# Residual transposed unnormed, with the norm's factors applied behind the projections

## What was changed

Five things change. (1) TensorE transposes `h` itself, half of it already inside the last projection of the block before. (2) The gains are kept as columns (`gcol`) and multiplied in where the transposed tiles are split, now one tile of 256 tokens at a time. (3) The inverse root is taken after the split, and applied behind the products: for q, k and the dense gate through a row `rstd_bc`, which TensorE makes from a diagonal; for v and the dense down product as a scale per token. VectorE, not ScalarE, keeps q and k. (4) In the last block the root's steps are put between the steps of the routing, ScalarE writes `hn` for the gather, and gathered tokens are scaled and split in four pieces per bank. The router's weights are loaded and split earlier. (5) TensorE multiplies constants in the first wait, in the routing and behind the first gather (`keep_warm`).

```diff
+            def x_hi_tiles(n, tiles):
+                for k in tiles:
                     c[s_xT].step()
                     act.wait_ge(s_xT, c[s_xT].now())
-                    nc.scalar.activation(
-                        x_hi[:, 2 * b:2 * b + 2].rearrange("p k t -> p (k t)"), bank[b][:, :],
-                        ACT.Copy).then_inc(s_xhi, c[s_xhi].step())
+                    nc.scalar.activation(x_hi[:, k], x_bank(n, k), ACT.Copy,
+                                         scale=gain_column(n, k)).then_inc(s_xhi, c[s_xhi].step())
...
+            act.wait_ge(s_gcolT, 1)
+            nc.scalar.activation(gcol[:, :], bank[3][:, 0:4 * KT], ACT.Copy).then_inc(s_gcol, 1)
+            act.wait_ge(s_gcol, 1)
+            x_hi_tiles(0, range(KT))
+            ahead()
...
             for t in range(TT):
                 act.wait_ge(s_x[t], 16)
                 for half in range(2):
                     ins = sum_squares(half, t)
             ins.then_inc(s_ssq, 1)
             ahead()
-            x_hi_parts()
-            ahead()
...
+            def keep_v(dst, n):
+                done.step(3)
                 act.wait_ge(s_free, done.now())
-                nc.scalar.activation(dst, bank[(done.n - SPLIT - 1) % 2][:, :], ACT.Copy,
-                                     scale=scale).then_inc(s_qkv, c[s_qkv].step())
+                act.wait_ge(s_bc, n)
+                for t in range(TT):
+                    ins = nc.scalar.activation(dst[:, t * QN:(t + 1) * QN],
+                                               bank[(done.n - SPLIT - 1) % 2][:, t * QN:(t + 1) * QN],
+                                               ACT.Copy, scale=rstd[:, t:t + 1])
+                ins.then_inc(s_v, 1)
...
+            x_hi_tiles(1, range(SK))
+            squares(1)
+            x_hi_tiles(1, range(SK, KT))
...
+            x_hi_tiles(3, range(SK))
+            squares(3)
+            x_hi_tiles(3, range(SK, KT))
             act.wait_ge(s_lgT, 1)
             nc.scalar.activation(lgT[:, :], bank[4][0:2 * NE, 0:T], ACT.Copy).then_inc(s_lgTread, 1)
+            act.wait_ge(s_nstep, 4 * ROOT_STEPS)
+            for t in range(TT):
+                nc.scalar.activation(hn[:, t], h[:, t], ACT.Copy, scale=rstd[:, t:t + 1]).then_inc(s_hn, 1)
...
+                    for kk in range(4):
+                        ins = nc.scalar.activation(g_hi[:, 4 * b + kk], bank[6 + b][:, kk * P:(kk + 1) * P], ACT.Copy,
+                                                   scale=gain_column(3, 4 * b + kk))
+                    ins.then_inc(s_ghi, c[s_ghi].step())
...
+            def rstd_diagonal():
+                for t in range(TT):
+                    ins = nc.vector.tensor_scalar(hn[:, 0, t * P:(t + 1) * P], ident[:, :], rstd[:, t:t + 1], None,
+                                                  ALU.mult)
+                ins.then_inc(s_diag, 1)
+            def keep_rstd_row(n):
+                dve.wait_ge(s_bcT, n + 1)
+                nc.vector.tensor_scalar(rstd_bc[:, :], bank[RSTD_BANK[n]][:, 0:T], 1.0, None,
+                                        ALU.mult).then_inc(s_bc, 1)
+                dve.wait_ge(s_bc, n + 1)
...
+            def x_lo_tiles(n, tiles):
+                for k in tiles:
                     c[s_xhi].step()
                     dve.wait_ge(s_xhi, c[s_xhi].now())
-                    nc.vector.tensor_tensor(x_lo[:, k].rearrange("p k t -> p (k t)"), bank[b][:, :],
-                                            x_hi[:, k].rearrange("p k t -> p (k t)").bitcast(F32),
-                                            ALU.subtract).then_inc(s_xlo, 1)
-            def add_chunk(ch, banks):
-                done.step()
+                    nc.vector.scalar_tensor_tensor(out=x_lo[:, k], in0=x_bank(n, k), scalar=gain_column(n, k),
+                                                   in1=x_hi[:, k].bitcast(F32), op0=ALU.mult,
+                                                   op1=ALU.subtract).then_inc(s_xlo, 1)
...
+            def keep_features(dst, scale):
+                done.step()
+                dve.wait_ge(s_free, done.now())
+                nc.vector.scalar_tensor_tensor(
+                    out=dst, in0=bank[(done.n - SPLIT - 1) % 2][:, :].rearrange("p (a t) -> p a t", a=2),
+                    scalar=scale, in1=rstd_bc[:, :].unsqueeze(1).to_broadcast([P, 2, T]), op0=ALU.mult,
+                    op1=ALU.mult).then_inc(s_qk, 1)
...
+            dve.wait_ge(s_gcol, 1)
+            x_lo_tiles(0, range(KT))
             ahead()
-            x_lo_parts()
             ahead()
+            make_rstd(0)
+            rstd_diagonal()
...
+                        if q == 0 and u == 0:
+                            keep_rstd_row(0)
+                        if u % 3 < 2:
+                            keep_features((a_qT, a_kT)[u % 3][:, q % 2, u // 3].rearrange("p (a t) -> p a t", a=2),
+                                          (DH ** -0.5, 1.0)[u % 3])
+                        else:
+                            done.step()
...
+            add_part(0, 0, (0, 1))
+            add_part(0, 1, (0, 1))
+            add_part(1, 0, (4, 6))
+            x_lo_tiles(1, range(2))
+            add_part(1, 1, (4, 6))
+            x_lo_tiles(1, range(2, SK))
             ahead()
+            x_lo_tiles(1, range(SK, KT))
+            make_rstd(1)
+            rstd_diagonal()
...
+            def scale_gate(j):
+                done.step(2)
+                dve.wait_ge(s_free, done.now())
+                for half in range(2):
+                    nc.vector.tensor_tensor(f_sg[:, half].rearrange("p (a t) -> p a t", a=2),
+                                            bank[4 + half][:, :].rearrange("p (a t) -> p a t", a=2),
+                                            rstd_bc[:, :].unsqueeze(1).to_broadcast([P, 2, T]),
+                                            ALU.mult).then_inc(s_gs, 1)
...
                 ins.then_inc(s_rstep, route.step())
+                if steps.n < 4 * ROOT_STEPS:
+                    root_step()
                 dve.wait_ge(s_rstep, route.now())
...
+            link(nc.vector.tensor_tensor(small["d"][:, :], small["m2"][:, :], small["m1"][:, :], ALU.subtract))
+            dve.wait_ge(s_nstep, steps.now())
+            nc.vector.tensor_tensor(small["d"][:, :], small["d"][:, :], rstd[:, :], ALU.mult).then_inc(s_diff, 1)
...
+                if k == 2 and waiting:
+                    pe.wait_ge(s_xlo, c[s_xlo].now(-2))
+                    transpose_x(waiting.pop(), 1)
...
+                        if t == 1 and kl % 2 == 0 and within is not None:
+                            transpose_x(within, 0)
...
+            def keep_warm(n, b):
+                for _ in range(n):
+                    matmul(bank[b][:, 0:P], ones[:, :], ident[:, :], start=True, stop=True)
...
+            def transpose_x(n, half):
+                if n:
+                    pe.wait_ge(s_h, 4 * (n - 1) + 2 * (half + 1))
+                for k in range(half * SK, (half + 1) * SK):
                     for t in range(TT):
-                        c[s_hn].step()
-                        pe.wait_ge(s_hn, c[s_hn].now())
-                        for k in range(half * SK, (half + 1) * SK):
-                            ins = nc.tensor.transpose(bank[k // 2][:, (k % 2) * T + t * P:(k % 2) * T + (t + 1) * P],
-                                                      hn[:, t, plain_tile(k)], ident[:, :])
-                            if t == TT - 1 and k % 2 == 1:
-                                ins.then_inc(s_xT, c[s_xT].step())
-                new_x[0] = 4
+                        ins = nc.tensor.transpose(x_bank(n, k)[:, t * P:(t + 1) * P], h[:, t, plain_tile(k)],
+                                                  ident[:, :])
+                    ins.then_inc(s_xT, c[s_xT].step())
+                if half == 0:
+                    new_x[0] = KT
+                    waiting.append(n)
...
+            def rstd_row(n):
+                pe.wait_ge(s_diag, n + 1)
+                for t in range(TT):
+                    ins = matmul(bank[RSTD_BANK[n]][:, t * P:(t + 1) * P], ones[:, :], hn[:, 0, t * P:(t + 1) * P],
+                                 start=True, stop=True)
+                ins.then_inc(s_bcT, 1)
...
+            transpose_x(0, 0)
+            pe.wait_ge(s_xlo, SK)
+            transpose_x(waiting.pop(), 1)
+            keep_warm(10, 2)
...
+            out_part(0, 1, 1, banks, x_hi, x_lo)
+            out_part(1, 1, 1, banks, x_hi, x_lo, within=1)
+            pe.wait_ge(s_h, 3)
...
+                        if kg == DOWN_GROUPS - 1 and half == 1 and t == 1:
+                            transpose_x(2, 0)
...
+            keep_warm(12, 7)
...
+            pe.wait_ge(s_hn, TT)
             gather()
+            keep_warm(5, 4)
```

More of the change, by code:

```diff
@@ L111, in trunk @@
         x_lo = place("x_lo", [P, KT, T], F32R)
-        gains = place("gains", [P, D])
+        gcol = place("gcol", [P, 4 * KT])
+        rstd_bc = place("rstd_bc", [P, T])
         ident = place("ident", [P, P])
```

(235 more changed lines are left out.)

78 lines of the change are left out of this document (29 added, 49 removed).

## What the kernel has to compute

```python
def rmsnorm(x, g):
    xf = x.astype(jnp.float32)
    y = xf * lax.rsqrt(jnp.mean(xf * xf, axis=-1, keepdims=True) + RMS_EPS)
    return (y * g.astype(jnp.float32)).astype(x.dtype)
...
    h = x
    for i in range(DEPTH):
        j = i // 2
        hn = rmsnorm(h, mix_norm[i])
        if i % N_MIXERS == 0:
            h = h + dilated_mixer(hn, dil_w_in[j], dil_w_out[j], slopes)
        else:
            h = h + stick_breaking_mixer(hn, sb_w_qkv[j], sb_w_out[j])
        hn = rmsnorm(h, ffn_norm[i])
        if i % 2 == 0:
            h = h + swiglu(hn, ffn_w_gate_up[j], ffn_w_down[j])
        else:
            h = h + moe_swiglu(hn, moe_w_router[j], moe_w_gate_up[j], moe_w_down[j])
    return rmsnorm(h, final_norm)
```

## Baseline

| what | value |
|---|---|
| time, median of 3 runs | 1787.97 us (1786.81 to 1788.47) |
| profiled execution, time | 1788.15 us |
| profiled execution, span | 1786.1 us |
| TensorE busy | 1733.1 us (97%) |
| VectorE busy | 1256.3 us (70%) |
| ScalarE busy | 1060.5 us (59%) |
| share of the chain that ended last: TensorE, VectorE, ScalarE | 95%, 2%, 1% |

### One profiled run, no edit

The page is one execution under the profiler, slowest core; times in us unless marked ns, Lnnn a source line. Parts: engine busy times, 40 slices in busy tenths (PEclk is TensorE's granted clock), DMA queues, the critical chain, the costliest instruction groups (busy, mean ns, idle before and its releaser), DMA issues.

```text
span 1786.1 us, 25142 instructions
## 1 busy us (share of the span) xinstructions
PE 1733.1 (97%) x9766; PEld 1493.2 (84%) x9766; DVE 1256.3 (70%) x984; ACT 1060.5 (59%) x925; POOL 57.6 (3%) x87
## 2 busy tenths in 40 slices
PE   7999999899999899889999999999999999999997
PEld 7999998699998888678888888888888888888885
DVE  5444454554444544578899899898888988988997
ACT  4444444444443455457677677677776776777775
POOL 1000000011110011100000000000000000000000
PEclk9999999999999999989999999999999999999998
DMA  9533432255555433259999999999999999999992
GB/s 332 182 122 119 133 125 98 71 200 178 178 189 189 148 129 113 84 204 361 342 361 360 346 353 366 343 351 348 352 362 338 362 362 342 359 361 342 353 365 93
DMA packets 255372, 460.72 MB, mean 258 GB/s; under 512 B 7104, under 2 KB 56256, under 8 KB 255312
## 3 DMA queue, kind: packets, MB, share of 16 engines
q1 hardware_dynamic: 254560, 457.21, 72.8%
q0 software_dynamic: 752, 2.65, 0.4%
HBM read 458.78 MB, written 1.05 MB: 257 GB/s over the span
## 4 chain that ended last, share of the span: by engine, by line
PE 95%; DVE 2%; ACT 1%; issue 1%; DMA 1%; DVEq 0%; SPq 0%; ACTq 0%
PE bank L1146 92%; PE bank L1516 1%; PE bank L1281 1%; PE bank L1246 1%; ACT w_hi L471 1%; DMA raw<-in_dil_w_in 1%; ACT hn L478 0%; DVE w_lo L754 0%; DVE newton L775 0%; DVE a_s L856 0%; DVE hn L791 0%; DVE nmax L861 0%; ACT a_s L529 0%; ACT a_pT L539 0%; DVE rstd L779 0%
## 5 line engine op out<-in xcount | busy, mean ns | idle before, releaser
L754 DVE TENSOR_TENSOR w_lo<-raw,w_hi 128x2048 fp32r<-128x2048 f32 x436 | 998.0, 2291 | 342.8 <-ACT w_hi L471 338.8
L471 ACT ACTIVATE w_hi<-raw 128x2048 fp32r<-128x2048 f32 x436 | 835.3, 1916 | 359.8 <-PE bank L1146 355.4
L1146 PE MATMUL bank<-w_hi,g_hi 128*128 128x512 f32 x896 | 356.9, 398 | 1.6 <-DVE g_lo L1032 1.6
L1146 PE MATMUL bank<-w_lo,g_hi 128*128 128x512 f32 x896 | 351.2, 392 | 0.0
L1146 PE MATMUL bank<-w_hi,g_lo 128*128 128x512 f32 x896 | 349.3, 390 | 0.0
L1146 PE MATMUL bank<-x_hi,w_hi 128*128 128x256 f32 x960 | 275.2, 287 | 1.8 <-DVE x_lo L800 1.8
L1146 PE MATMUL bank<-x_hi,w_lo 128*128 128x256 f32 x960 | 272.8, 284 | 0.0
L1146 PE MATMUL bank<-x_lo,w_hi 128*128 128x256 f32 x960 | 272.6, 284 | 0.0
L1146 PEld LDWEIGHTS bank<-w_lo,g_hi 128*128 128x128 f32 x896 | 168.2, 188 | 38.3
L1146 PEld LDWEIGHTS bank<-w_hi,g_hi 128*128 128x128 f32 x896 | 168.5, 188 | 35.1 <-issue 1.8
L1146 PEld LDWEIGHTS bank<-w_hi,g_lo 128*128 128x128 f32 x896 | 168.5, 188 | 35.0
(11 more groups left out here) (180 smaller groups left out, 1612.1 us busy)
## 6 DMA issues: line engine op xcount, KB each, us to landing
raw<-in_moe_w_gate_up SPq DMA_DIRECT2D x224, 1024.0 KB, 5.3
raw<-in_moe_w_down SPq DMA_DIRECT2D x112, 1024.0 KB, 5.1
raw<-in_dil_w_in SPq DMA_DIRECT2D x36, 1024.0 KB, 5.0
raw<-in_ffn_w_gate_up SPq DMA_DIRECT2D x28, 1024.0 KB, 5.1
raw<-in_ffn_w_down SPq DMA_DIRECT2D x14, 1024.0 KB, 5.0
raw<-in_sb_w_qkv SPq DMA_DIRECT2D x12, 1024.0 KB, 5.1
raw<-in_dil_w_out SPq DMA_DIRECT2D x4, 1024.0 KB, 4.9
raw<-in_sb_w_out SPq DMA_DIRECT2D x4, 1024.0 KB, 5.0
```

The lines of the kernel that those rows point to most:

```text
L471: nc.scalar.activation(w_hi[:, b], raw[:, a], ACT.Copy).then_inc(s_hi, c[s_hi].step())
L754: nc.vector.tensor_tensor(w_lo[:, b], raw[:, a], w_hi[:, b].bitcast(F32), ALU.subtract).then_inc(s_split, c[s_split].step())
L1146: return nc.tensor.matmul(*a, **k)
```

## Forecast, written ahead of the run

TensorE was taken to bound the kernel nearly everywhere. Savings of 5.5, 6 and 4 us at the later norms, less added costs of 1.5, 1 and 1 us, gave -12 us, or 1776 us, range 1768 to 1784.

## Timing with the edit

Change in run time: +0.33%.

The changed kernel takes 1793.83 us (median of 7 runs, 1793.15 to 1795.12) against 1787.76 us (7 runs, 1786.81 to 1788.47): ratio 1.0033, 95% interval 1.0022 to 1.0045. It is slower by 6 us, where 12 us less were forecast.

A forecast was written before the change was run, and what follows sets the result against it.

The forecast's parts named there:

- the three later norms: Second, third and fourth norms, where TensorE waited 16.7 us for normalised rows: 5.5, 6 and 4 us saved.
- the first stage: First norm and projections: early transposes save 0.7 us, constant multiplications 1.5 us, queues lose 2 to 3 us; sum 0.
- The warmer gather: Last block, before the first expert product: a warmer gather gives back 1 us, within the 4 us saved there.
- Added work: Three row broadcasts on TensorE cost 1.5 us, q/k evictions on VectorE 1 us, short token copies in the experts 1 us.
- The rival for a slower kernel: VectorE makes TensorE wait 0.7 us at each of 32 q/k evictions, 22 us, ending near 1798 us; chance of slower 0.05.

## Looking back

### Why the prediction was wrong

**Main cause, and what was left out of the sum.** The sum (-12 us) had no term for where tiles lie in SBUF, and that term is larger than all the others. Replacing one 4096-byte row of gains by two small tiles moved every tile that the stages share, among them the stationary operands of the expert, dense down products and of the second attention's output, from remainder 64 to 192 modulo 512 bytes. Their products then followed each other every 233.3 ns instead of 229.4 ns in the experts. A turn of the expert loop went from 124.66 to 126.80 us, 17 us in 8 turns. Some 1.5 us came in the dense down products: 336 of them, every 233.3 ns instead of 228.9 ns. Padding the changed kernel by 384 bytes, back to remainder 64, gave a turn of 124.76 us and 1778.95 us; shifting the kernel before by 128 bytes, to remainder 192 and with nothing else changed, gave 126.74 us a turn and 1806.78 us. This is shown in both directions.

The dense down products also show which access counts: from 530 to 588 us the other engines touch weight tiles alone, which did not move, and the products are slower all the same, so it is TensorE's own reading of its stationary operand and not another engine's access to a moved tile.

How the place acts is not shown: the weight loads themselves have a mean of 188 ns at either remainder, and nothing in these runs looks inside the reads. The Trainium skill, in "TensorE: Matmul & The Clock Gate", section "Step-by-step: what each phase is for", says that the moving operand and the weight load read SBUF through ports of their own, and that loading the next weights takes no read bandwidth from the running product. Here only the operand that is loaded moved in the expert and down products, and the pace of the products moved with it; the measurement decides for planning, whatever the path. The Trainium skill, in "SBUF — State Buffer", section "Operand start alignment", asks for a start at a multiple of the element size, adding "This is about legality, not speed"; every placement here obeys it, and the kernel before differs by 19 us between two of them, the changed one by 24 us between its slowest and its fastest (1793.83 and 1770.03 us).

**What the change is worth without that term.** With the shared tiles at remainder 64 in both kernels it takes 1778.95 us against 1787.84 us, 8.9 us less; with both at 192, 1793.83 us against 1806.78 us, 13.0 us less. The forecast was 12 us less. That its sum comes near is partly luck: in the profiled execution at remainder 64 the three later norms gave 19.1 us instead of 15.5, the first stage lost 6.1 us instead of nothing (1 us of it a late arrival of the gains), and the first attention 5.0 us, part of it by a stretch at 1.2 GHz near its end that the changed kernel's profiled execution without a pad did not have (0.61 granted from 333 to 346 us against 1.00 from 318 to 346 us).

**The three later norms: right in mechanism and nearly in size.** They were to save 5.5, 6 and 4 us. From the traces the stretches around them shrank by 4.1 us (with 1.5 us of slower down products in it), 7.7 us and 4.6 us; with the tiles back at the old remainder by 5.5, 7.7 and 5.9 us. At the third norm the gap from the last add to the first product fell from 8.8 to 2.7 us, the 6 us of the forecast; what the forecast left out is that the products behind it no longer start at the low clock (granted 0.84 over the 6.4 us behind the gap before, 1.00 now), an estimate of 1 us from these two figures. In the later norms TensorE no longer waits for root and scaling (16.7 us before); it waits 1.8 us for the trailing parts of x and 1.1 us for the residual.

**The first stage: wrong, +5.1 us instead of 0.** The prediction named the mechanism, squares between the first two weight splits and root and diagonal queued on VectorE ahead of the third, but priced it at 2 to 3 us and set gains against it. What it mis-sized was that queue. Root and diagonal take 2.9 us (20.7 to 23.6 us) ahead of the distance masks, and with the later second weight split the split of the third weight tile begins at 28.98 us instead of 25.03 us. Behind it VectorE keeps the row of roots and only then the first q tile, 1.1 us more, and TensorE's third unit needs q's bank. That wait was 3.6 us, and behind it the clock fell to half speed (0.51 granted from 33.0 to 36.4 us). The constant products did what was counted on, the first projections ran at full clock (1.00 from 17 to 26 us, 0.52 from 17.0 to 20.5 us before), but the later wait gave that back. The first projection also began at 16.62 us, not earlier than 15.83 us, since the gains' rows kept TensorE waiting until 6.7 us and the weight split queued behind all eight x tiles. With the root moved into the time in which VectorE waits for GpSimd's masks, the wait fell from 3.5 to 1.1 us and the half clock went (1.00 granted from 30 to 38 us); the kernel took 1772.94 instead of 1778.95 us, of which about 3.5 us are an estimate for the move and the rest is scatter in the clock and in the arrival of the gains.

**The warmer gather: not there in the profiled execution of the change.** One microsecond was counted; the gather took 6.77 us after (granted clock 0.66 from 753 to 763 us) and 6.49 us before (0.65 from 765.5 to 774 us). In the profiled executions of the three padded variants of the changed kernel it took 5.39 to 5.45 us, so the gain exists but not in every execution.

**Added work: right in size.** q and k on VectorE, with what else it gained, cost the rest of the first attention 0.2 us (1 us forecast for both attentions); in the second, q and k are made in the third norm's stretch, which shrank by more than forecast. The first row of roots took TensorE 0.4 us (1.5 us forecast for three). Token copies in four pieces cost 0.1 us a turn: 124.76 us against 124.66 us at the same remainder (1 us in all forecast).

**The rival for a slower kernel** was VectorE holding TensorE up at each of 32 evictions, 1798 us. The kernel did get slower, and not by this: only the first q tile made TensorE wait long enough to be a term, 3.6 us.

### What to carry to other kernels

When a change adds, drops or resizes a tile, compare the addresses of all tiles behind it, modulo 512 bytes, before crediting the difference to what the change meant to do; a pad that restores the old remainder is one line and separates the two. When TensorE is busy for the whole stretch before and after and the stretch still grows, divide it by its products: a pace that changes at full clock is a cause of its own. A saved wait early in a kernel is worth little if the queue of the engine that now does more moves the same wait one tile further on.

### What the runs showed of the hardware that was not expected

- Products of 128x128 by 512 columns in `float32r`, back to back at granted clock 1.00, started every 227.5 ns in the experts with shared tiles at remainder 128 modulo 512 bytes, every 229.0 ns at 64, and every 233.3 ns at 192. Whether 512 is the right modulus, or 256 would tell as much, was not tried. In the dense down products the paces were 226.8, 228.9 and 233.3 ns.
- These paces belong to this pair of operands, with the streamed weight tiles at remainder 128. The products that put an expert's tokens back in their places (`put`) read both operands from the shared tiles, and there the order of 64 and 192 is the other way: from the first start to the fourth 0.70 us in the kernel before (64), 0.69 us in the same kernel shifted by 128 bytes (192) and 0.68 us in the changed kernel at 128, or 233, 230 and 227 ns a product. The other groups of four in these traces repeat this within 1 ns, but for the first group of the kernel before (231 ns) and the last ones, which wait for their operands. The changed kernel shows it less cleanly: 230 ns in 14 of 17 groups at 192 and 233 to 234 in the other three, 231 to 233 ns at 64. So the remainder of the stationary operand alone is not the rule.

```profile
904.31 0.40 PE L1146 MATMUL bank<-out_hi,put 128*128 128x512 f32 x1
...
905.01 0.40 PE L1146 MATMUL bank<-out_lo,put 128*128 128x512 f32 x1
```

```profile
907.66 0.39 PE L1147 MATMUL bank<-out_hi,put 128*128 128x512 f32 x1
...
908.35 0.40 PE L1147 MATMUL bank<-out_lo,put 128*128 128x512 f32 x1
```

```profile
902.43 0.39 PE L1248 MATMUL bank<-out_hi,put 128*128 128x512 f32 x1
...
903.11 0.39 PE L1248 MATMUL bank<-out_lo,put 128*128 128x512 f32 x1
```

- The q, k and v products of 256 columns, none of whose operands moved, kept their pace: a run of 112 of them took 13.89 us before and 13.87 us after.
- One 3.6 us wait of TensorE was followed, from 33.0 us, by 3.4 us at 1.2 GHz; a wait of 1.1 us in the same place, with the root moved behind the masks, was not. The Trainium skill, in "TensorE: Matmul & The Clock Gate", section "What's actually happening", has these same two levels, and the trace agrees: 0.51 granted, then 1.00.
